# A two-layer decoder trunk: moving sums of the first two tiles by shifted matmuls, loads reordered, tile 3's norm early, ten in-projection parts ahead of tile 1

## What was changed

For tile 0 the moving sums with windows 2 and 4, and for tile 1 those with 2, 4 and 8, are no longer made by VectorE. The normalised chunk is kept in bf16 with its 16 preceding rows, and TensorE adds `w` matmuls over columns shifted by 0 to w-1 rows, the unshifted one with a second set of weights scaled by 1 - w (`poolb`). For tile 0 the first 16 rows, whose counts are smaller, are made apart (`edge16`). The short first part of the parameters is loaded first, tile 1's input comes in four parts right behind tile 0's, the pooling weights come by GpSimd's queue ahead of the casts, the casts are issued between tile 0's `x1`, and the convolution parameters come last. The joint phase runs ten parts of tile 0 and then ten of tile 1 (`AHEAD` 4 to 5), with two bank pairs instead of three until tile 1's first part; the first five weight pieces are copied to DRAM after the tenth part. Tile 3's norm and the windows of four of its chunks move from its in-phase neighbour (tile 2's in-projection) to tile 1's out-projection. The banks of the k, q and v projections are fixed by a table.

```diff
@@ plan_in @@
-        if n == 2:
-            puts(p, "pe", 0, ("nm", m, 0))
-            puts(p, "act", 1, ("ln", m, 0), ("xp", m, 0))
-            for i, (a, b) in enumerate(PAIRS):
-                puts(p, "pool", 1 + 2 * i, ("x1", m, a), ("x1", m, b))
-                puts(p, "dve", 2 + 2 * i, *windows(m, a, b)[:3])
-                puts(p, "dve", 3 + 2 * i, *windows(m, a, b)[3:])
         for i in range(8):
             c = 7 - i
-            s = i if n > 2 else 6 + i
+            s = i if n > 2 else (1, 2, 3, 4, 5, 6, 7, 8)[i]
+            if n == 2 and i >= 4:
+                puts(p, "dve", (0, 1, 3, 4)[i - 4], *window(m, c))
+                if i > 4:
+                    puts(p, "pool", (0, 2, 3)[i - 5], ("x1", m, c))
@@ plan_out, n == 1 @@
-        puts(p, "pe", 14, ("nm", m, 1))
-        puts(p, "act", 13, ("ln", m, 1), ("xp", m, 1))
+        puts(p, "pe", 11, ("nm", m, 1))
+        puts(p, "act", 11, ("ln", m, 1), ("xp", m, 1))
         for c in range(8):
-            puts(p, "dve", 15 + c // 2, ("ap", m, 1, c))
             puts(p, "act", 14 + c // 2, ("sq", 3, 0, c))
-            puts(p, "pool", 15 + c // 2, ("ss", 3, 0, c))
+            puts(p, "pe", 15 + c // 2, ("na", 3, 0, c))
+            puts(p, "dve", 12 + c // 2, ("ap", m, 1, c))
+        puts(p, "act", 18, ("ln", 3, 0), ("xp", 3, 0))
+        for i in range(5):
+            puts(p, "pool", 18 + i, ("x1", 3, 7 - i))
+            if i < 4:
+                puts(p, "dve", 20 + (3 * i) // 2, *window(3, 7 - i))
@@ plan_first @@
-    for i, (a, b) in enumerate(PAIRS):
-        if i:
-            puts(p, "dve", i - 1, *windows(1, a, b))
-        at = (1, 3, 5, 6)[i]
-        puts(p, "pe", at, ("pm", 1, a), ("pm", 1, b))
-        puts(p, "act", at, ("pe", 1, a), ("pe", 1, b))
-        puts(p, "dve", at + 1, ("hp", 1, a), ("hp", 1, b))
...
+    puts(p, "dve", 0, *window(1, 7))
+    puts(p, "dve", 0, ("hp", 1, 5), ("hp", 1, 4))
+    puts(p, "dve", 1, *window(1, 6))
+    puts(p, "pe", 3, ("pm", 1, 7), ("pm", 1, 6))
...
+    for at, to, a, b in ((0, 2, 1, 0), (1, 3, 3, 2), (2, 4, 5, 4), (4, 5, 7, 6)):
+        puts(p, "act", at, ("sq", 1, 1, a), ("sq", 1, 1, b))
+        puts(p, "pe", to, ("na", 1, 1, a), ("na", 1, 1, b))
...
-AHEAD = 4
+AHEAD = 5
@@ schedule, the start @@
+    out["pe"] += [("banks", "start"), *adds(0, 0, *range(8)), *adds(1, 0, 0, 1, 2, 3), *pools(0, 7, 6), *adds(1, 0, 4, 5, 6, 7),
+                  *pools(0, 5, 4, 1, 0), *adds(0, 1, 7, 6), *pools(0, 3, 2), *adds(0, 1, 5, 4, 1, 0), *pools(1, 1, 0),
+                  *adds(0, 1, 3, 2), *pools(1, 3, 2, 5, 4)]
...
+    out["dve"] += [("pw", 3), ("pw", 2), ("pw", 0), ("pw", 1), *window(0, 7), *window(0, 6), *window(0, 5), *window(0, 4),
+                   ("x3", 0, 1), ("x3", 0, 0), *into_h(0, 7, 6), ("x3", 0, 3), ("x3", 0, 2), *into_h(0, 5, 4, 1, 0, 3, 2),
+                   *(("ap", 0, 1, c) for c in range(8)), *into_h(1, 1, 0, 3, 2)]
+    out["pool"] += [x for i, c in enumerate((7, 6, 5, 4, 1, 0, 3, 2)) for x in (("x1", 0, c), ("wc", i))[:2 if i < NSLOT else 1]] + [("x1", 1, c) for c in (1, 0, 3, 2, 5, 4, 7, 6)]
@@ the joint phase's banks @@
+                pairs = 3
+                if s[1] == "first":
+                    pairs = 2
+                    m_ring = [6, 7, f_ring[4]]
+                    sum_bank = f_ring[5]
@@ sync_program @@
-            q.dma_start(out=par[:, :], in_=par_d[:, :]).then_inc(d_par, 16)
+            q.dma_start(out=par[:, 0:P_CW], in_=par_d[:, 0:P_CW]).then_inc(d_par, 16)
+            for n in range(2):
+                for i in range(4):
+                    q.dma_start(out=hb(n)[:, 2 * i:2 * i + 2, :],
+                                in_=x_d[n].rearrange("p (c t) -> p c t", c=8)[:, 2 * i:2 * i + 2, :]).then_inc(d_x[n][i], 16)
...
+                if s == ("in", 0, 2 * AHEAD - 1):
+                    wait_full(q, s + (1,))
+                    for kept in range(AHEAD):
+                        keep(kept)
+                    kept = AHEAD
@@ tensor_program, pm @@
+                    if shifted(n, g):          # n < 2 and g < 2 + n
+                        lo = 0 if n else 16
+                        w = 2 ** (g + 1)
+                        for kc in range(2):
+                            if n == 0:
+                                pe.matmul(bank(s)[:, 0:16], poolw[:, o + kc * 256:o + kc * 256 + 128], edge16[:, 2 * g + kc, :],
+                                          start=(kc == 0), stop=(kc == 1))
+                        for kc in range(2):
+                            for j in range(w):
+                                wp = poolw if j else poolb
+                                m = pe.matmul(bank(s)[:, lo:512], wp[:, o + kc * 256:o + kc * 256 + 128],
+                                              xin(n, 2 * g + kc)[:, 16 + lo - j:528 - j],
+                                              start=(kc + j == 0), stop=(kc == 1 and j == w - 1))
```

More of the change, by code:

```diff
@@ L46 @@
 P_SK = 82
-P_CW = 98
+P_IC = 98
+P_CW = P_IC + 64
 P_CB = P_CW + 264
 P_BV = P_CB + 88
-P_IC = P_BV + 256
-P_DT = P_IC + 64
+P_DT = P_BV + 256
 NP = P_DT + 256
@@ L236, in squares @@
         return [("sq", n, i, c) for c in chunks]
[L237 to L249, removed]
+    def pools(n, *chunks):
+        return [("pm", n, c) for c in chunks]
+    def evict(n, *chunks):
+        return [("pe", n, c) for c in chunks]
@@ new lines, in into_h @@
+    def into_h(n, *chunks):
+        return [("hp", n, c) for c in chunks]
+    out["pe"] += [("banks", "start"), *adds(0, 0, *range(8)), *adds(1, 0, 0, 1, 2, 3), *pools(0, 7, 6), *adds(1, 0, 4, 5, 6, 7),
+                  *pools(0, 5, 4, 1, 0), *adds(0, 1, 7, 6), *pools(0, 3, 2), *adds(0, 1, 5, 4, 1, 0), *pools(1, 1, 0),
+                  *adds(0, 1, 3, 2), *pools(1, 3, 2, 5, 4)]
+    out["act"] += [*squares(0, 0, *range(8)), ("ln", 0, 0), ("xp", 0, 0), *squares(1, 0, 0, 1, 2, 3), *evict(0, 7, 6),
+                   *squares(1, 0, 4, 5, 6, 7), ("ln", 1, 0), ("xp", 1, 0), *evict(0, 5, 4), *squares(0, 1, 7, 6),
+                   *evict(0, 1, 0), *squares(0, 1, 5, 4), *evict(0, 3, 2), *squares(0, 1, 1, 0, 3, 2), ("ln", 0, 1), ("xp", 0, 1),
+                   *evict(1, 1, 0, 3, 2, 5, 4)]
@@ L266, in in_phase @@
         nonlocal ncast
-        out["pe"].append(("banks", "in"))
+        out["pe"].append(("banks", "first" if len(ins) > 22 else "in"))
         for s, (t, jj) in enumerate(ins):
@@ L383, in build @@
             pe_sums.setdefault(s[1:3], []).append(s[3])
+    pw_count, k = {}, 0
+    for s in steps["dve"]:
+        if s[0] == "pw":
+            k += 4 if s[1] < 3 else 2
+            pw_count[s[1]] = k
     first_sums = [s for s in steps["pe"] if s[0] == "na" and s[3] != pe_sums[s[1:3]][-1]]
@@ L426, in build @@
         if s[0] == "banks":
-            order = oldest(6) if s[1] == "in" else [0, 2, 4, 6] if s[1] == "start" else [*oldest(6), 6]
-            if s[1] == "in":
+            order = oldest(6) if s[1] in ("in", "first") else [0, 2, 4, 6] if s[1] == "start" else [*oldest(6), 6]
+            if s[1] in ("in", "first"):
                 f_ring = [b + ag for b in order for ag in range(2)]
                 m_ring = s_ring = [6, 7]
+                pairs = 3
[3 more added lines that the diff above has]
+                    sum_bank = f_ring[5]
             else:
@@ L438, in build @@
             for ag in range(2):
-                take(f_ring[2 * (fk % 3) + ag], s + (ag,))
+                take(f_ring[2 * (fk % pairs) + ag], s + (ag,))
             fk += 1
@@ L449, in build @@
                 sk += 1
-        elif s[0] in ("k", "q", "v", "o", "nm", "pm"):
+        elif s[0] in ("o", "nm", "pm"):
             keys = [s]
+        if s == ("in", 1, 0):
+            pairs, fk, m_ring = 3, 2, [6, 7]
         if s[0] == "na" and s[3] == pe_sums[s[1:3]][0]:
-            take(s[1], ("nm",) + s[1:3])
+            if s[1] < 2:
+                take(sum_bank if s[1:3] == (1, 1) else s[1], ("nm",) + s[1:3])
+            else:
+                keys = [("nm",) + s[1:3]]
         for key in keys:
@@ L467, in build @@
         par = sb("par_s", [128, NP], F32)
[L468 removed]
+        drv = sb("drv", [128, 46], F32)
         ones_bf = sb("ones_bf", [128, 128], BF16)
@@ L489, in build @@
         xn = [R[:, 15360 + 1056 * i:15360 + 1056 * (i + 1)].bitcast(F32) for i in range(2)]
-        wide = R[:, 0:8448].bitcast(F32).rearrange("p (c t) -> p c t", c=8)
+        wide = R[:, 0:4224].bitcast(F32).rearrange("p (c t) -> p c t", c=4)
+        xb = [R[:, 4224 + 2112 * i:6336 + 2112 * i].rearrange("p (c t) -> p c t", c=4) for i in range(2)]
+        poolb = R[:, 8448:9984]
+        edge16 = R[:, 9984:10048].rearrange("p (c t) -> p c t", c=4)
+        win16 = R[:, 10048:10112].bitcast(F32).rearrange("p (c t) -> p c t", c=2)
         win = [R[:, 17472 + 1024 * i:17472 + 1024 * (i + 1)].bitcast(F32) for i in range(2)]
         poolw = R[:, 19520:21568]
+        late = [R[:, 1056 * i:1056 * i + 528] for i in range(2)]
```

(154 more changed lines are left out.)

32 lines of the change are left out of this document (18 added, 14 removed).

## What the kernel has to compute

```
# per batch element: x (4096, 1024), f32, two layers
for layer in (0, 1):
    hn = rms_norm(h, norm_mix[layer])
    if layer == 0:   # pooling mixer: 4 groups of 256 channels, windows w = 2, 4, 8, 16
        p = (sum of the last w rows of hn) / min(t + 1, w) - hn
        mix = (p @ pool_w[group] + pool_b) * pool_scale
    else:            # sliding-window attention, window 128, 16 heads, 4 kv heads, ALiBi, sinks
        mix = attention(hn) @ w_o
    h = h + mix
    hn = rms_norm(h, norm_ffn[layer])
    u = hn @ ffn_w_in[layer]                    # 1024 -> 5632
    c = causal_depthwise_conv3(u) + conv_b
    h = h + (c[:2816] * silu(c[2816:])) @ ffn_w_out[layer]
out = rms_norm(h, norm_f)
```

## Where the time went without the edit

| what | value |
| --- | --- |
| three timed executions | 2668.47 us median (2488.45 to 2681.89) |
| the profiled execution, own time | 2488.48 us |
| its span, slowest core (all cores) | 2487.4 us (2479.2 to 2487.4) |
| TensorE matmuls busy | 2327.0 us, 94% |
| VectorE busy | 1839.2 us, 74% |
| ScalarE busy | 1395.9 us, 56% |
| GpSimd busy | 1230.8 us, 49% |
| granted TensorE clock, mean of a core | 0.983 to 0.987 of full speed |

### Its profile

One profiled execution on the slowest core, in us unless ns is written; L12 is line 12 of the kernel. 1 busy time (PEld: TensorE's weight loads), 2 busy tenths in 40 slices (PEclk: granted clock), 3 DMA queues, 4 the chain that ended last, 5 costly groups with the idle time before them and its releaser, 6 DMA issues.

```text
span 2487.4 us, 44761 instructions; the slowest of 8 cores (2479.2 to 2487.4 us)
## 1 busy us (share of the span) xinstructions
PE 2327.0 (94%) x11606; PEld 1056.3 (42%) x11833; DVE 1839.2 (74%) x3457; ACT 1395.9 (56%) x2737; POOL 1230.8 (49%) x1896
## 2 busy tenths in 40 slices
PE   3799888899999999999999999999999999999997
PEld 0244333344434444444444444444444444444443
DVE  6788457787878786777777777868868777777583
ACT  3566136272727275666567567656666675665352
POOL 5345446464746463453345445535635554455232
PEclk9899999999999999999999999999999999999999
DMA  9284795696969674754533533633634535435442
GB/s 236 62 182 94 188 298 131 196 215 207 207 202 216 203 206 147 194 175 153 178 130 134 199 137 117 209 134 122 210 122 157 184 127 181 159 127 174 156 171 92
DMA packets 66166, 418.72 MB, mean 168 GB/s; under 512 B 7296, under 2 KB 7424, under 8 KB 33408
## 3 DMA queue, kind: packets, MB, share of 16 engines
q1 hardware_dynamic: 59584, 376.01, 45.4%
q0 software_dynamic: 6336, 39.85, 10.5%
HBM read 404.82 MB, written 73.40 MB: 192 GB/s over the span
## 4 chain that ended last, share of the span: by engine, by line
PE 50%; DVE 27%; issue 10%; ACT 5%; POOL 3%; DMA 3%; DVEq 1%; SPq 0%; ACTq 0%; POOLq 0%; another core or an unknown queue 0%
PE ps L718 20%; PE ps L730 14%; DVE acc L1007 11%; DVE acc L1011 10%; PE ps L772 5%; PE ps L835 4%; DVE hn L1074 3%; PE ps L810 3%; DMA wbf<-wslot 2%; PE ps L796 2%; PE ps L824 1%; ACT acc L863 1%; PE ps L780 1%; POOL region L1213 1%; DVE region L1025 1%
## 5 line engine op out<-in xcount | busy, mean ns | idle before, releaser
L718 PE MATMUL ps<-hn,wslot 128*128 128x512 bf16 x5508 | 1246.3, 381 | 24.1 <-DVE hn L1074 11.5
L718 PEld LDWEIGHTS ps<-hn,wslot 128*128 128x128 bf16 x5632 | 551.3, 98 | 692.3 <-issue 42.3
L863 ACT ACTIVATE acc<-ps,par_s 128x512 f32<-128x512 f32 x704 | 539.7, 773 | 497.8 <-PE ps L718 480.0
L1007 DVE SCALAR_TENSOR_TENSOR acc<-ps,par_s,acc 128x512 f32<-128x512 f32 (+1 forms) x704 | 527.7, 750 | 205.5 <-ACT acc L863 156.8
L730 PE MATMUL ps<-act,wslot 128*128 128x512 bf16 x2564 | 595.0, 381 | 35.6 <-DVE h L1017 24.7
L1011 DVE SCALAR_TENSOR_TENSOR acc<-ps,par_s,acc 128x512 f32<-128x512 f32 (+1 forms) x704 | 526.9, 748 | 56.8 <-DVE acc L1007 1.9
L1164 POOL TENSOR_TENSOR act<-acc 128x512 bf16<-128x512 f32 x330 | 363.2, 1101 | 252.9 <-ACT acc L871 247.9
L1195 POOL TENSOR_TENSOR region<-region,rec 128x1024 bf16<-128x1024 bf16 x128 | 241.9, 1893 | 329.3 <-DVE rec L1115 329.2
L730 PEld LDWEIGHTS ps<-act,wslot 128*128 128x128 bf16 x2640 | 245.8, 98 | 342.4 <-issue 74.8
L871 ACT ACTIVATE acc<-acc 128x512 f32<-128x512 f32 x352 | 220.8, 629 | 212.6 <-DVE acc L1011 174.1
L936 ACT ACTIVATE region<-region,negm 128x257 bf16<-128x257 f32 x512 | 254.4, 500 | 124.6 <-DVE negm L1104 124.0
(11 more groups left out here) (64 smaller groups left out, 1534.3 us busy)
## 6 DMA issues: line engine op xcount, KB each, us to landing
wslot<-wbf SPq DMA_DIRECT2D x186, 1024.0 KB, 5.8
wslot<-wbf SPq DMA_DIRECT2D x120, 704.0 KB, 4.6
mid<-h SPq DMA_DIRECT2D x32, 512.0 KB, 5.8
h<-mid SPq DMA_DIRECT2D x8, 2048.0 KB, 11.9
out<-h SPq DMA_DIRECT2D x16, 1024.0 KB, 9.9
wbf<-wall POOLq DMA_DIRECT2D x15, 1024.0 KB, 18.1
h<-x SPq DMA_DIRECT2D x7, 2048.0 KB, 19.6
wslot<-wall POOLq DMA_DIRECT2D x11, 1024.0 KB, 17.5
```

Of the source, the lines that this page charges most:

```text
L718: m = pe.matmul(bank(s + (ag,)), w[:, kc * 512 + sub * 128:kc * 512 + sub * 128 + 128], hn_of(n)[:, kc, :], start=(kc == 0), stop=(kc == K ...
L863: a.activation(out=acc[k % NACC][:, ag, 0:512], in_=bank(key), func=AF.Identity, bias=pc(cb), scale=pc(w2)).then_inc(a_ia, 1)
L1007: v.scalar_tensor_tensor(out=buf[:, ag, 1:min(to, 513)], in0=bank(key)[:, 0:min(to, 513) - 1], scalar=pc(w), in1=buf[:, ag, 1:min(to, 513) ...
```

## On the chip

The edit saved 2.3% of the run time.

The changed kernel takes 2431.3 us (median of three executions, 2431.2 to 2433.2) against 2488.5 us for the kernel before; ratio 0.977, 95% interval 0.9741 to 0.9798.

The account below looks back on a forecast made before the run. After its start the kernel was taken as bound by TensorE and VectorE together. Gains of 9, 8 to 12 and 6 to 8 us, less 2 to 4, made about 25 us off 2488.5: 2463 us, range 2445 to 2483.

Parts of the forecast that it names:

- Small parameters first bring tile 0's first norm some 5 us forward.: At the kernel's start: loading the small parameters first brings tile 0's first norm about 5 us earlier.
- The in-projection at pace near 56 us instead of 65.: First joint in-projection: matmuls at pace near 56 us instead of 65, a gain of 9 us.
- Inside the joint phase ... 8 to 12 us more.: Joint phase: VectorE keeps some 17 us of tile 1's work against 25, tile 1 no longer starves; 8 to 12 us.
- Tile 3's ... windows leave its crowded phase: 6 to 8 us.: Tile 3's four scan windows leave its crowded phase, where TensorE was little busy at 380 to 390 us; 6 to 8 us.
- Holding back the weight copies ... 2 to 4 us: Loss taken off: weight copies to DRAM held until ten parts are done, two bank pairs instead of three; 2 to 4 us.

Follow-up runs that it names:

- old start: Kernel before plus spread windows, bank table and tile 3 early; no shifted matmuls, old load order, eight parts of tile 0 ahead: 2443.2 us, ratio 0.9817.

## Looking back

### Why the prediction was wrong

The direction was right; the forecast gain of 25 us (its terms add up to 19 to 27) was less than half of the measured 57, 2488.5 to 2431.3 us, because the sum left two parts of the change out.

**The main cause of the outcome is how work is placed in the stages behind the start, not the start.** The change also spreads the scans and normalisations of the next pooled tile over the out-projection, one chunk per 9/4 slots instead of per 3/2, which neither the shortened diff nor the text beside it shows. Alone this took the kernel from 2488.5 to 2472.2 us (ratio 0.9933, 16.7 us): VectorE had executed two windows between two of the additions that free the out-projection's PSUM banks, 5.8 us for a piece that TensorE does in 4.91 us, and each of four stages fell from about 44 to about 40 us. The change also gives the k, q and v projections fixed banks, which the text ahead of the prediction names. Alone this took 15.4 us off by its ratio of 0.9938; the eight out-projections ahead of attention tiles are each 2.3 to 2.6 us shorter, since scores and transposes no longer wait for ScalarE to empty a bank that a late q projection holds. Together these are 32 us of some 57, and the prediction gave them nothing, without a reason: every term of its sum lies in the first 440 us. It named TensorE and VectorE together as the limit behind the start, and took no gain there. But VectorE is busy for 32.76 us of such an out-projection both before (44 us long) and with the spread (40 us): what stalled TensorE was the spacing of the instructions that free banks, not their sum. The Trainium skill, in Trainium Kernel Development and Optimization, section Best Practices, says that consistent bubbles can mean that SBUF or PSUM ran out; the trace before agrees, with 4.7 us of waits on the bank-freeing addition in one of the four stages.

**"Small parameters first bring tile 0's first norm some 5 us forward."** Wrong: the root of the first norm began at 18.73 us before and at 18.68 us after. Parameters landed early, but tile 0's own input landed only at 16.5 us, where GpSimd's wait for it had ended at 12.3 us before. One wait was exchanged for another of the same end. That tile 1's input and the pooling weights, now loaded beside it, held it up is likely, and was not tried alone.

**"The in-projection at pace near 56 us instead of 65."** Wrong in sign: the first convolution tap came at 70.1 us against 65.8, and the in-projection's matmuls follow one another from 68.1 us on against 66.1. The added matmuls were priced right (48 in 10.4 us, 0.216 each) but not where TensorE waited: tile 1's stand in its order from 57.7 to 68.1 us, right ahead of tile 0's first in-projection, while tile 0's normalised chunks were made from 59.4 us on. And these came no earlier either (56.4 us before): with six scans fewer VectorE saved 4.8 us of scans and not 8.5, since each took 1.95 us on average instead of 1.41, and 5.5 us of the chain of waits, from 42.4 us on, went to tile 0's first 16 rows, which are made apart.

**"Inside the joint phase ... 8 to 12 us more."** Too small: the phase fell from 178.1 to 163.9 us, 14.2 us. Of these TensorE's idle time at 90 to 120 us fell by 8.9 us. The new start as a whole was forecast at about 16 us (9 and 8 to 12, less 2 to 4) and is worth 11.9 us, from 2443.2 us with everything but it to 2431.3 us. Putting ten parts of tile 0 first is not needed for that: with eight the changed kernel takes 2431.7 us. With the old start it alone brings 7.2 us, from 2443.2 to 2436.0 us. Which of the start's other parts does the work stays open: the shifted matmuls and the order of the loads were not tried apart.

**"Tile 3's ... windows leave its crowded phase: 6 to 8 us."** Right in size, by luck: with this part alone the kernel is 7.7 us faster (ratio 0.9969), but as the difference of two larger numbers. Tile 2's in-projection fell by 16.4 us, and tile 1's out-projection, for which the forecast charged nothing, grew by 9.8 us. TensorE now waits there for 5.5 us on tile 3's squares, besides the wait for weights that it had before (6.0 us before, 6.5 us now).

**"Holding back the weight copies ... 2 to 4 us" off.** Not seen, though not excluded: at the end of tile 1's out-projection the changed kernel leads the one with the old start and all else by 9.9 us, no less than at the end of the joint phase (9.5 us). The delayed copies and the two bank pairs were not tried alone.

### What to carry to other kernels

Price every edit of a diff at every stage it reaches, small ones first: a spacing constant that acts in four stages and a bank choice that acts in eight were worth more than the rewritten start-up. In a stage bound by TensorE, compare the spacing of the instructions that free its banks with the time of one piece, 5.8 us against 4.91 here, whatever the busy share of the engine that does it. Before a load is put first, look for what lands just behind it.

### What the runs showed of the hardware

A VectorE instruction that overlaps one of GpSimd can last until that one ends, however small it is. The changed kernel's timeline at the start:

```profile
42.41 1.26 POOL L1336 TENSOR_TENSOR region<-h,rst 128x512 bf16<-128x512 f32 x1
42.42 1.28 DVE L1145 TENSOR_TENSOR region<-region,par_s 128x16 f32<-128x16 f32 x1
```

The product over 128 x 16 takes 1.28 us, and both end within 0.03 us of each other; the same form in the kernel before, with GpSimd idle from 38.8 to 45.0 us, takes a seventh of it:

```profile
40.14 0.18 DVE L1035 TENSOR_TENSOR region<-region,par_s 128x16 f32<-128x16 f32 x1
```

Likewise the six scans of the changed kernel's start take 1.95 us on average against 1.41 us for the twelve before, which took part of the gain of having fewer. The Trainium skill, in GPSIMD Engine Reference, section Specifications, says that GpSimd's SBUF interfaces are shared with VectorE, with contention for VectorE instructions that have two SBUF inputs; these rows agree. Additions with one operand in PSUM were not held up: two of them (L1170) took 1.29 us together from 40.64 us on, beside a GpSimd instruction that ran from 41.00 to 42.27 us.
